# Reading expert weights in 16,384-byte runs and norming the first layer tile by tile

## The edit

The first norm of layer 0 takes squares, root and reciprocal tile by tile; its root has the division and epsilon built in, its copies out of PSUM follow two tiles behind, and the loads ahead of the projections are reordered, with the first projection's weights split into two loads. All three expert matrices are read as `(p h c)` instead of `(h p c)`, so a partition's 16,384 bytes are one run in DRAM instead of two of 8,192 bytes. To keep rows matched, the feed-forward norm writes its rows in permuted column order (two operations per tile), and gate and up columns are read by the matmul in interleaved pairs.

```diff
@@ class Norm (the first norm) @@
             def act(self, act, link):
-                ss, ms = SM[:, 0:NT], SM[:, 8:8 + NT]
+                nc.scalar.activation(SM[:, 17:18], SM[:, 18:19], ACT.Sqrt)
                 for t in range(NT):
                     self.wait_x(act, t)
                     r = rows(t)
-                    link(nc.scalar.activation(self.JUNK[0:r, :], X[0:r, t, :], ACT.Square, accum_out=ss[0:r, t:t + 1]))
-                nc.scalar.activation(SM[:, 16:17], part[:, 0:1], ACT.Square).then_inc(n_squares, 1)
-                act.wait_ge(n_means, self.at(1, 1))
-                nc.scalar.activation(SM[:, 24:24 + NT], ms, ACT.Sqrt).then_inc(n_roots, 1)
+                    nc.scalar.activation(self.JUNK[0:r, :], X[0:r, t, :], ACT.Square, accum_out=SM[0:r, t:t + 1])
+                    nc.scalar.activation(SM[:, 16:17], SM[:, 18:19], ACT.Square).then_inc(n_squares, 1)
+                    act.wait_ge(n_squares, t + 1)
+                    nc.scalar.activation(SM[0:r, 24 + t:25 + t], SM[0:r, t:t + 1], ACT.Sqrt, scale=1.0 / D, bias=SM[0:r, 200:201]).then_inc(n_roots, 1)
+                    if t >= 2:
+                        self.copies(act, t - 2)
+                self.copies(act, NT - 2)
+                self.copies(act, NT - 1)
...
             def dve(self, dve, link):
-                ss, ms, rt, rr = SM[:, 0:NT], SM[:, 8:8 + NT], SM[:, 24:24 + NT], SM[:, 32:32 + NT]
-                dve.wait_ge(n_squares, self.at(1, 1))
-                nc.vector.tensor_scalar(ms, ss, 1.0 / D, EPS, ALU.mult, ALU.add).then_inc(n_means, 1)
-                dve.wait_ge(n_roots, self.at(1, 1))
-                link(nc.vector.reciprocal(rr, rt))
                 for t in range(NT):
+                    r = rows(t)
+                    dve.wait_ge(n_roots, t + 1)
+                    link(nc.vector.reciprocal(SM[0:r, 32 + t:33 + t], SM[0:r, 24 + t:25 + t]))
                     self.scale(dve, t)
@@ class Ffn, scale @@
-                nc.vector.scalar_tensor_tensor(out=self.HN[t][0:r, :], in0=X[0:r, t, :], scalar=SM[0:r, 32 + t:33 + t], in1=FG[0:r, :],
-                                               op0=ALU.mult, op1=ALU.mult).then_inc(f_h_ready, 1)
+                for h in range(2):
+                    mine = lambda v: v.rearrange("n (p h c) -> n h p c", h=2, c=4)[:, h]
+                    last = nc.vector.scalar_tensor_tensor(out=self.HN[t][0:r, h * HB:(h + 1) * HB].rearrange("n (p c) -> n p c", c=4), in0=mine(X[0:r, t, :]),
+                                                          scalar=SM[0:r, 32 + t:33 + t], in1=mine(FG[0:r, :]), op0=ALU.mult, op1=ALU.mult)
+                last.then_inc(f_h_ready, 1)
@@ mixer_sp @@
-            sp.dma_start(KC[:, :], A["keep"]).then_inc(keep_in, 16)
             for t in range(TT):
                 sp.dma_start(X[:, t, :], A["x_prompt"][0, t * 128:(t + 1) * 128, :]).then_inc(x_in[t], 16)
+                if t == 0:
+                    norm0.sp(sp)
+                    sp.dma_start(KC[:, :], A["keep"]).then_inc(keep_in, 16)
             sp.dma_start(X[0:NS_, TT, :], A["x_sample"][:, 0, :]).then_inc(x_in[TT], 16)
-            norm0.sp(sp)
+            sp.dma_start(WQA[:, :, 512:640], wi[:, :, 512:640]).then_inc(E["wqa_in"], 16)
             sp.dma_start(M["mc"], A["mixc"]).then_inc(E["mc_in"], 16)
-            sp.dma_start(WQA, wi[:, :, 0:640]).then_inc(E["wqa_in"], 16)
+            sp.dma_start(WQA[:, :, 0:512], wi[:, :, 0:512]).then_inc(E["wqb_in"], 16)
@@ mixer_pe @@
+            pe.wait_ge(keep_in, 16)
+            for t in range(TT):
+                norm0.turn(pe, t)
             pe.wait_ge(E["mc_in"], 16)
...
-            norm0.pe(pe)
-            pe.wait_ge(n_copied, HALVES)
-            pe.wait_ge(E["cbuf_copied"], 1)
+            pe.wait_ge(n_copied, 2 * TT)
...
             for g in range(len(HEADS_IN)):
                 for k in range(KT):
                     product(g, k)
+                if g == 0:
+                    norm0.turn(pe, TT)
+                    pe.wait_ge(E["wqb_in"], 16)
+            pe.wait_ge(n_copied, HALVES)
+            pe.wait_ge(E["cbuf_copied"], 1)
@@ mixer_dve @@
+            norm0.dve(dve, link)
             dve.wait_ge(E["line_made"], 1)
             link(V.tensor_copy(M["line"][0:AH, :], P[0:AH, 7, 0:384]))
             V.tensor_copy(M["sbias"][0:AH, :], M["line"][0:AH, 127:256]).then_inc(E["line_out"], 1)
-            norm0.dve(dve, link)
@@ load_weights @@
-                src = src.rearrange("(h p c) f -> p h c f", h=2, p=128)
+                src = src.rearrange("(p h c) f -> p h c f", h=2, p=128)
@@ gate_up @@
-                                last = nc.tensor.matmul(P[q * CAP:(q + 1) * CAP, bank, 0:HF], Q["xt"][:, c, h, :], w[:, h, c, q * HF:(q + 1) * HF],
+                                last = nc.tensor.matmul(P[q * CAP:(q + 1) * CAP, bank, 0:HF].rearrange("s (a b) -> s a b", b=2), Q["xt"][:, c, h, :],
+                                                        w[:, h, c, :].rearrange("p (a q b) -> p q a b", q=2, b=2)[:, q],
                                                         start=(h == 0 and c == 0), stop=(h == 1 and c == 3))
```

More of the change, by code:

```diff
@@ L178, in __call__ @@
                 self.eng.wait_ge(self.s, self.base + self.n)
-        n_gain_in, n_squares, n_means, n_roots, n_h_ready, n_turned, n_copied = (
-            sem(f"norm_{x}") for x in "gain_in squares means roots h_ready turned copied".split())
+        n_gain_in, n_squares, n_roots, n_h_ready, n_turned, n_copied = (
+            sem(f"norm_{x}") for x in "gain_in squares roots h_ready turned copied".split())
         HALVES = 2 * TT + 1
@@ L245, in dve @@
             def dve(self, dve, link):
-                ss, ms, rt, rr = SM[:, 0:NT], SM[:, 8:8 + NT], SM[:, 24:24 + NT], SM[:, 32:32 + NT]
-                dve.wait_ge(n_squares, self.at(1, 1))
-                nc.vector.tensor_scalar(ms, ss, 1.0 / D, EPS, ALU.mult, ALU.add).then_inc(n_means, 1)
-                dve.wait_ge(n_roots, self.at(1, 1))
-                link(nc.vector.reciprocal(rr, rt))
                 for t in range(NT):
+                    r = rows(t)
+                    dve.wait_ge(n_roots, t + 1)
+                    link(nc.vector.reciprocal(SM[0:r, 32 + t:33 + t], SM[0:r, 24 + t:25 + t]))
                     self.scale(dve, t)
-            def pe(self, pe):
-                for t in range(NT):
-                    self.turn(pe, t)
         f_squares, f_means, f_roots, f_h_ready, f_turned, f_copied, f_wr_in, f_gain_in, f_folded, f_logits = (
@@ L413, in build @@
         M["spw"] = M["kt"].rearrange("p t h d -> p (t h d)")
-        names = """wqa_in wqk_in wva_in wg_in wv_in wog_in wo_in mc_in sink_in wc_in rel_in gmr_in cbuf_in rel_set line_made
+        names = """wqa_in wqb_in wqk_in wva_in wg_in wv_in wog_in wo_in mc_in sink_in wc_in rel_in gmr_in cbuf_in rel_set line_made
                    line_out m_row line_stored bias_in cbuf_turned cbuf_copied pads_set ones_set dense dense_copied
@@ L560, in mixer_pe @@
             nc.tensor.matmul(P[0:AH, 7, 0:384], M["rel"][0:33, :], cat("bucket")[0:33, :], start=True, stop=True).then_inc(E["line_made"], 1)
-            pe.wait_ge(keep_in, 16)
             pe.wait_ge(E["cbuf_in"], 16)
@@ L883, in mixer_act @@
             link = Chain(act, act_seq)
-            act.wait_ge(keep_in, 16)
             act.wait_ge(small_set, 1)
             norm0.act(act, link)
-            for t in range(NT):
-                norm0.copies(act, t)
             cp = lambda o, i: nc.scalar.activation(o, i, ACT.Copy)
@@ L1073, in mixer_dve @@
             V = nc.vector
-            V.memset(SM[:, :], 0.0).then_inc(small_set, 1)
+            V.memset(SM[:, 0:200], 0.0)
+            V.memset(SM[:, 201:256], 0.0)
+            V.memset(SM[:, 200:201], EPS).then_inc(small_set, 1)
             V.memset(M["rel"][32:33, :], -BIG).then_inc(E["rel_set"], 1)
+            norm0.dve(dve, link)
             dve.wait_ge(E["line_made"], 1)
@@ L1437, in mixer_dve @@
             return link.n
-        norm0 = Norm(0, A["norm_mix"][0], M["ht"], M["hn"], M["gain"], 0, AR[:, 0:D], lambda e, t: e.wait_ge(x_in[t], 16))
+        norm0 = Norm(0, A["norm_mix"][0], M["ht"], M["hn"], M["gain"], 5, M["qa"].rearrange("p a b -> p (a b)")[:, 0:D], lambda e, t: e.wait_ge(x_in[t], 16))
         bf16 = mybir.dt.bfloat16
@@ L1960, in moe_dve @@
                 V.memset(lg, 0.0)
-                V.memset(SM[:, 200:201], EPS)
                 V.tensor_scalar(m5[:, 11, :], count_row[:, 0:NT], 256.0, -SKIP, ALU.mult, ALU.add)
```

## What the kernel has to compute

```python
def rmsnorm(x, g):
    xf = x.astype(jnp.float32)
    y = xf * lax.rsqrt(jnp.mean(xf * xf, axis=-1, keepdims=True) + EPS)
    return (y * g.astype(jnp.float32)).astype(x.dtype)
...
    def expert_block(args):                    # D = 1024, FF = 512
        xblk, e = args
        hid = jax.nn.silu(xblk @ w_eg[e]) * (xblk @ w_eu[e])
        return hid @ w_ed[e]
...
    for layer in range(DEPTH):
        h = rmsnorm(x, norm_mix[layer])
        y = ab_mixer(h, ...) if layer % 2 == 0 else conformer_conv(h, ...)
        x = x + y
        x = x + hier_moe(rmsnorm(x, norm_ffn[layer]), ...)
    return rmsnorm(x, norm_final)
```

## The kernel as it stood

| What | Value |
|---|---|
| time, median of three runs | 1675.57 us (1672.82 to 1676.64) |
| the profiled execution, its own time | 1675.23 us |
| its span | 1673.5 us |
| TensorE busy (matmul) | 1346.4 us, 80% of the span |
| VectorE, ScalarE, GpSimd busy | 465.7, 338.6, 316.0 us |
| hardware DMA queue | 86,040 packets, 452.41 MB, 66.9% of 16 engines' span |
| software DMA queue | 13,056 packets, 24.62 MB, 5.5% |
| packets in all, and those under 8 KB | 99,156 and 49,912 |
| expert weight loads | 192 of 2,048 KB, 34.3 to 34.5 us from issue to landing |
| mean DMA rate over the span | 286 GB/s |

### Profiler output for the unedited kernel

One profiled execution on the slowest core, in us unless ns is written; L12 is line 12 of the kernel. 1 busy time (PEld: TensorE's weight loads), 2 busy tenths in 40 slices (PEclk: granted clock), 3 DMA queues, 4 the chain that ended last, 5 costly groups with the idle time before them and its releaser, 6 DMA issues. The chain is left out here.

```text
span 1673.5 us, 20802 instructions
## 1 busy us (share of the span) xinstructions
PE 1346.4 (80%) x7894; PEld 737.9 (44%) x7894; DVE 465.7 (28%) x988; ACT 338.6 (20%) x720; POOL 316.0 (19%) x413
## 2 busy tenths in 40 slices
PE   5999989948977777777756999894998777777871
PEld 3544555625544444444423444442554444444440
DVE  1067544240111010110117898524111101101004
ACT  3144233121100000000003555431111000000002
POOL 1110020101211111111103887101121111111110
PEclk9999868878999999999986999996999999999996
DMA  8810020469999999999986202306999999999994
GB/s 211 257 60 1 9 42 13 55 257 418 417 421 420 420 421 420 420 420 420 421 319 220 113 0 83 126 26 268 380 418 419 420 421 420 420 419 420 420 405 180
DMA packets 99156, 477.83 MB, mean 286 GB/s; under 512 B 25586, under 2 KB 28690, under 8 KB 49912
## 3 DMA queue, kind: packets, MB, share of 16 engines
q1 hardware_dynamic: 86040, 452.41, 66.9%
q0 software_dynamic: 13056, 24.62, 5.5%
HBM read 467.24 MB, written 28.27 MB: 296 GB/s over the span
## 5 line engine op out<-in xcount | busy, mean ns | idle before, releaser
L1622 PE MATMUL psum<-ring,arena 128*64 128x256 f32 x4096 | 471.5, 384 | 96.2 <-DMA ring<-in_w_expert_up 56.4
L1622 PEld LDWEIGHTS psum<-ring,arena 128*64 128x64 f32 x4096 | 294.6, 138 | 255.4 <-DMA ring<-in_w_expert_up 78.2
L1643 PE MATMUL psum<-ring,arena 128*64 128x512 f32 x1024 | 240.6, 612 | 77.7 <-issue 76.1
L1746 POOL COPY arena<-arena 128x1 int32 (+1 forms) x122 | 23.3, 191 | 794.6 <-DVE arena L1724 645.0
L1643 PEld LDWEIGHTS psum<-ring,arena 128*64 128x64 f32 x1024 | 80.0, 139 | 193.5 <-issue 189.8
L1724 DVE COPY arena<-psum 128x512 f32<-128x512 f32 x64 | 44.3, 692 | 328.0 <-PE psum L1643 328.0
L2201 PE MATMUL psum<-arena,ring 128*128 128x512 f32 x256 | 116.1, 605 | 1.5 <-PEq L121 1.5
L1715 DVE TENSOR_TENSOR arena<-psum,arena 128x256 f32<-128x256 f32 x64 | 27.2, 424 | 305.1 <-ACT arena L1687 305.1
L2161 POOL TENSOR_TENSOR ring<-ring 128x512 f32<-128x512 f32 x82 | 104.4, 1274 | 20.5 <-ACT ring L2361 9.9
L1681 ACT ACTIVATE arena<-psum 128x512 f32<-128x512 f32 x64 | 38.2, 597 | 322.1 <-PE psum L1609 322.1
L2473 DVE SCALAR_TENSOR_TENSOR psum<-arena,psum 128x512 f32<-128x512 f32 x129 | 97.4, 755 | 7.7 <-PE psum L2215 3.5
(11 more groups left out here) (422 smaller groups left out, 1205.1 us busy)
## 6 DMA issues: line engine op xcount, KB each, us to landing
ring<-in_w_expert_gate SPq DMA_DIRECT2D x64, 2048.0 KB, 34.3
ring<-in_w_expert_up SPq DMA_DIRECT2D x64, 2048.0 KB, 34.5
ring<-in_w_expert_down SPq DMA_DIRECT2D x64, 2048.0 KB, 34.4
ring<-in_w_pw SPq DMA_DIRECT2D x4, 2048.0 KB, 25.4
ring<-y_rows SPq DMA_DIRECT2D x16, 512.0 KB, 7.6
ring<-in_w_in_mix SPq DMA_DIRECT2D x3, 2048.0 KB, 42.7
ring<-in_w_out_mix SPq DMA_DIRECT2D x1, 4096.0 KB, 19.1
ring<-in_w_pw SPq DMA_DIRECT2D x1, 4096.0 KB, 13.2
```

What stands on the lines that cost most here:

```text
L1622: last = nc.tensor.matmul(P[q * CAP:(q + 1) * CAP, bank, 0:HF], Q["xt"][:, c, h, :], w[:, h, c, q * HF:(q + 1) * HF], start=(h == 0 and c ...
L1643: last = nc.tensor.matmul(P[q * CAP:(q + 1) * CAP, 4, :], Q["hidt"][:, c, h, :], ring(u)[2][:, h, c, q * HB:(q + 1) * HB], start=(h == 0 a ...
```

## On the chip

The edit saved 1.2% of the run time.

| What | Before | After |
|---|---|---|
| time, median | 1674.6 us (4 runs) | 1654.26 us (4 runs, 1652.64 to 1658.87) |
| ratio, 95% interval | | 0.9884 [0.9867, 0.9901] |
| the profiled execution, its span | 1675.23, 1673.5 us | 1654.49, 1652.7 us |
| hardware DMA queue | 86,040 packets, 66.9% | 62,504 packets, 66.6% |
| expert loads, issue to landing | 34.3 to 34.5 us | 42.3 to 42.6 us |

A forecast was written before the change was run, and what follows sets the result against it. The prediction took the two expert passes to be bound by the DMA that brings the weights. It summed 1675.6 - 22 (packets) - 5 (front) to about 1648 us, expected between 1618 and 1672 us.

The forecast's parts named there:

- the direction: Whole kernel: faster with chance 0.79, the same 0.08, slower 0.13.
- the bound: Two expert passes: limited by the DMA bringing weights at 411 to 420 GB/s; TensorE has some 3 us to spare.
- the packet term: Expert weight stream: half as many, twice as long packets save 22 us, about a third of an upper 65 us.
- The front term: Kernel start: norming by tile brings projections forward about 7 us, a wait for split query weights gives some back: 5 us.
- The strongest way to a slower kernel: Expert gate and up: TensorE reads interleaved pairs at half rate, 14.1 us instead of 7.06; time about 1850 us.
- The two operations of the feed-forward norm: Feed-forward norm: two operations per tile cost under 1 us in all.

## Looking back

### Why the direction and the bound were right and the packet term too large

The main cause of the gain is the smaller number of DMA packets in the weight stream. The expert passes are bound by that stream: its engines are busy for 1.01 of the time before and after, and the rate rises from 420 to 426 GB/s. With the longer runs alone, and the old first norm, the kernel took 1660.51 us against 1673.77 us, by the ratio of the runs 12.6 us less (8.9 to 16.2); with the new first norm alone it took 3.7 us less (1.0 to 6.2); both together are at 0.9884 of before, 19.4 us less. In the traces, the longer runs alone shorten the two expert passes by 7.0 and 6.5 us.

The bound was read rightly. The forecast said that TensorE has some 3 us per expert to spare, from the 11.75 us at which experts follow each other when the weights lie ready and the 15.0 us that three matrices take at 420 GB/s. The change made TensorE slower by 0.34 us per expert, and the kernel still followed the rate of the stream: 408 GB/s at 4 KB runs, 420 at 8 KB, 426 at 16 KB.

The step that failed is the size of the packet term. The forecast drew a line through the 312 ns of an 8 KB weight packet and the 113 ns of the software queue's packets, took 47 ns as the fixed part, and a third of the resulting 65 us as the likely gain: 22 us. (From 624 to 578 ns it is 7.4%, which is 71 us of 960 and not 65.) Measured were 12.6 us. The packets of the software queue are gathers and scatters; the forecast said that they are dearer, and kept a third of a number that rested on them. No row gave that third, so that it came within a factor of two is luck. Runs at three packet sizes gave the fixed part: with 4 KB runs everywhere the kernel was 23.4 us slower than with 8 KB (1694.55 against 1671.17 us, both with the new first norm), and in the first expert pass (from its first load behind the routing to its last down product) the two steps, 4 to 8 KB and 8 to 16 KB, gave 9.1 and 9.4 ns for each packet saved, in the second pass 9.6 and 9.8 ns. By 9.4 ns and the rate of the 8 KB packets, a plain packet of the 1.9 KB that the software queue moves would take an estimated 79 ns; its gathers and scatters took 113 ns, so the line through both made the fixed part too large. At 9.4 ns the 1,536 packets that each engine no longer handles (192 matrices, 128 runs fewer each, 16 engines) are worth 14.4 us, inside the measured interval. The hardware queue's count falls by 23,536 and not by 24,576, as the reordered front adds 1,040 packets, with the front alone too. The Trainium skill, page "DMA: Bandwidth & Descriptors", section "Measured (HBM→SBUF, 128 partitions, SWDGE, issued from GpSimd)", puts the floor of a small transfer at about 10.5 ns per packet. That is 0.67 us of a whole transfer divided by its 64 packets, while the 9 to 10 ns here are the time of one engine; the two are not the same quantity, and no run here shows the page's.

The front term was 5 us, and 3.7 us (1.0 to 6.2) were measured, but by another way than forecast, so that the size fits is luck. The projections were to begin 7 us earlier, with 2 us given back in a wait for the split query weights. They began 5.9 us earlier, and that wait never came: the second part of the weights was issued at 9.7 us and landed 12.5 us later, at 22.2 us, while the first group still ran until 29.96 us. What was given back is the first group itself. Its 16 matmul records took 8.84 us, while before 80 took 34.60 us, which makes 6.92 us for 16. With the sample tile's transposes, 0.66 us, now between the groups, this explains the drop from 5.94 us ahead, at the start of the projections, to 3.45 us ahead at the value projections behind them. The weight loads of the group show the pace (timeline of the kernel after):

```profile
22.14 0.34 PEld L581 LDWEIGHTS psum<-arena,ring 128*128 128x128 f32 x1 [0.52 <-issue]
22.99 0.34 PEld L581 LDWEIGHTS psum<-arena,ring 128*128 128x128 f32 x1 [0.52 <-issue]
...
25.08 0.19 PEld L581 LDWEIGHTS psum<-arena,ring 128*128 128x128 f32 x1 [0.24 <-issue]
25.51 0.19 PEld L581 LDWEIGHTS psum<-arena,ring 128*128 128x128 f32 x1 [0.24 <-issue]
```

They come 0.85 us apart until 24.65 us and 0.43 us apart from then on. Ahead of the group the transposes now ran tile by tile, with 2.66, 0.31 and 0.46 us of idle time before the second to fourth; before, they ran on for 6.24 us, with under 0.5 us of idle time at a stretch up to the projections, and these were at full pace from the start. The traces do not follow the 3.45 us to the end. With the new first norm alone the kernel was 2.4 us ahead of before at the value projections, but 0.9 us at the first expert load behind the routing; with the longer runs alone, and the old norm, it was 0.45 us behind at the first point and 3.45 us ahead at the second. In single executions the stretch between thus shifts by 1.5 to 3.9 us, from a cause that stays open, and the front's gain rests on the times alone.

The strongest way to a slower kernel, interleaved pairs read at half rate, did not come. Gate and up took 7.40 us per expert instead of 7.06, 5% and not 100%. The Trainium skill, page "SBUF — State Buffer", section "Door 1: The DMA port swizzle", says that two accesses to one 16-byte line keep full bandwidth. A pair of float32 is two accesses, and the trace agrees but for those 5%. They lie in the time TensorE has to spare: with plain columns, and down left at 8 KB runs, the kernel took 1661.0 us, 6.9 us more than with the whole change by the ratios, and at 9.4 ns the longer packets of the down matrices alone are worth an estimated 4.8 us.

The two operations of the feed-forward norm took 0.74 us each instead of one of 1.28 us, 0.2 us more per tile. Over five tiles in two layers that is 2 us of VectorE's time, where the forecast put the cost under 1 us in all; how much of it reaches the kernel's time was not tried.

### What to carry to other kernels

Where the DMA engines are full and the packets already long, price longer runs by packets saved times the fixed cost of one, and take that cost from two lengths of the same kind of transfer: here 9 to 10 ns, so that 8 to 16 KB is worth 1.4% of the rate and 4 to 8 KB 2.9%. Packets of another kind, such as gathers and scatters, give a far too large number. When work at the start is moved forward, read where the engine behind it is at the next stage, not when its first instruction begins.

### What the runs showed of the hardware

TensorE's first projection matmuls ran at half pace for some 3.5 us after sparser work, while the granted clock reads 1.00, the level of 2.4 GHz, in 21 to 25 us (last three numbers: granted clock, DMA share, GB/s):

```profile
21.00:23.00 2.00, 2.00 (x5) 0.92 (x5) 0.80 (x6) 0.00 (x0) 1.47 (x2) 1.00 1.25 271
23.00:25.00 2.00, 2.00 (x4) 0.85 (x3) 0.00 (x0) 0.00 (x0) 0.03 (x1) 1.00 0.95 278
```

With the new first norm alone it lasted some 6 us (10.06 us for the first 16 records). All four kernels with the new norm show it, and neither of the two with the old one. A row with a clock of 1.00 at the start of a program thus does not show that the matmuls run at full pace; what held them was not tried.

A gather waits longer beside longer packets. From issue to landing its median rose from 6.8 to 9.0 us and a scatter's from 6.7 to 8.1 us; beside 4 KB packets both were at 6.1 us. The gather, before and then after, on the issuing lines:

```profile
DMA to landing us min/median/max: 4.9/6.8/8.2
```

```profile
DMA to landing us min/median/max: 4.1/9.0/10.3
```

Inside the passes gathers are issued ahead, and it costs nothing. At the head of a pass TensorE waits for the first gather: 10.66 us instead of 9.09 in the first pass, 10.14 instead of 9.64 in the second. In the first pass the DMA engines are busy all the while (1.00 to 1.02 of each 10 us from 360 to 390 us), so its 1.6 us hold the stream up nowhere. In the second their share falls to 0.66 at 1160 to 1170 us, where before it fell to 0.65 at 1170 to 1180 us, so the 0.5 us there may count; this was not tried by itself.
